# Down projections and w_o by halves of the tokens, down weights kept in SBUF, beta moved to the key's token, one v_new for both scan directions

## The chip, the cores and the metric

The kernel runs on the eight cores of one Trainium2 chip. The cores do not exchange data: cores 0 and 1 take one latent sequence of 1024 tokens each, cores 2 to 5 take four context sequences of 256 tokens each, and cores 6 and 7 repeat the work of two of those (their output is not used). All run the same program. The metric is the device time of the slowest core in microseconds.

## The reference

One layer, then a final RMSNorm. Model width 1024, FFN width 2816, 8 heads of 128.

```python
def _swiglu(x, wg, wu, wd):
    return (jax.nn.silu(x @ wg) * (x @ wu)) @ wd

x = x + 0.5 * g1 * _swiglu(_modulate(_rmsnorm(x, p['norm_ffn1']), sh1, sc1), ...)
mix, s_f, s_b = _mixer(_modulate(_rmsnorm(x, p['norm_mix']), sh2, sc2), ...)
x = x + g2 * mix
x = x + 0.5 * g3 * _swiglu(_modulate(_rmsnorm(x, p['norm_ffn2']), sh3, sc3), ...)
```

The mixer has a gated convolution branch and a bidirectional gated DeltaNet branch, both merged by `w_o`. In the DeltaNet, per chunk and direction:

```python
tmat = lower + eye                      # lower = (k*beta) k^T * decay, strictly lower
rhs = [v * beta, k * beta * exp(gc)]
u, w = triangular_solve(tmat, rhs)
v_new = u - w @ s
o = q_dec @ s + a_intra @ v_new
s = s * g_last + k_dec.T @ v_new
```

The kernel takes chunks of 128 tokens, so a head has 8 scan steps per direction. The first v_new of the backward direction belongs to the last chunk.

## The kernel before, in words

Activations lie transposed, 128 channels on the partitions and 1024 tokens along them: `xT` is the residual stream (f32, 8 tiles), `uT` the normed and modulated input of the matmuls (bf16). A half is 512 tokens, one PSUM bank; a pair of banks is `pst[i]`, and `bank(6)` and `bank(7)` take the column sums of the norms. Instructions are written out by hand for each engine; each engine runs its own in order, and named semaphores (`Sig`) tie them. `q.wait_ge(*sig.at(key))` waits until the step of that key is done.

The program runs in stages (us in the profile below): start, position table and first norm (0 to 62); gate/up 0 with the adaLN vectors between (62 to 242); down 0 (242 to 320); norm (to 333); qkv with convolution taps (to 445); eight heads of the mixer (to 928), where head h's matmuls are interleaved with the scan of head h-1; the tail with the last scan, the output projections and `w_o` (to 1031); norm; gate/up 1 (1042 to 1194), down 1 (to 1272), final norm and output.

A norm: VectorE adds a projection's result to `xT` (L1086, `x_update`), ScalarE squares it (L795), TensorE sums the squares over the channels with a matrix of ones (L361, L367), ScalarE makes 1/rms by Ln and Exp (L802, L804), VectorE multiplies by it and by the scale (L1076), ScalarE adds the shift and writes `uT` (L812). In `down` (L412) the loop runs over the eight output tiles j, inside over both halves; the sums of tile j-2 follow tile j. In `w_o` (L755, in `tail`) it is the same with 8 matmuls per half in place of 22. All norm work after the last tile stands between this projection and the next.

After a norm the first matmuls of gate/up (L397 to L402) and of qkv (L500) do half 0 of three groups and then half 1 of the three.

Weights are f32 in HBM and become bf16 in the DMA. They go through a ring of four slots (`RING`), in the order of a list of chunks, each 128 x 4096 (a down chunk 128 x 2816), in eight transfers issued by GpSimd at L1439. GpSimd waits for the matmuls that last read the slot, then issues. Its queue is in order, so a chunk that waits holds those behind it. The down chunks are chunks of the ring like the others. In the first FFN the adaLN chunks 4 to 9 stand between the gate/up chunks, since their vectors are needed only later.

The scan of head h-1: TensorE multiplies w by the state (L655), VectorE makes v_new for each direction (L1272: PSUM times -beta, plus u), TensorE multiplies k by v_new (L662) and makes the output (L671, L672), VectorE updates the state (L1284 on even steps; on odd steps L1289 in f32 for the state output, then L1293 to bf16). u comes from the solved matrix times v, times beta, in L1266.

Of the kernel before, what the change touches and what calls it, by code (L numbers as in the profile page):

```python
# [54 lines left out]
def build_nc(final):  # L55
# [31 lines left out]
    with ExitStack() as es:  # L87
# [54 lines left out]
        yT = arena[:, 0:16384].bitcast(F32).rearrange("p (a n) -> p a n", a=8)  # L142
# [35 lines left out]
        uv = [tiles8(carve(1024, home="x")) for d in range(2)]  # L178
# [71 lines left out]
        ld_c = [sig(f"const_in{i}") for i in range(5)]  # L250
        ld_x = [sig(f"x_in{i}") for i in range(8)]
# [61 lines left out]
        add_down(0, 0, 8)  # L313
# [30 lines left out]
        def _(e):  # L344
# [34 lines left out]
            def gu_half(l, ft, m, half):  # L379
                r = slot(("gu", l, ft // 2))  # L380
                ps = pst[(2 * ft + m) % 3]
                for c in range(8):
                    if ft == 0 and m == 0:
                        q.wait_ge(*(u_odd if l == 0 and c % 2 else u_done).at((2 * l, c, half)))
                    o = (m * 8 + c) * 256 + (ft % 2) * 128
                    i = e.matmul(ps[:, half * 512:(half + 1) * 512], lhsT=r[:, o:o + 128], rhs=uT[:, c, half * 512:(half + 1) * 512], start=(c == 0), stop=(c == 7))  # L386
                return i

            def free_pair(l, n):
                if n >= 3:  # L390
                    q.wait_ge(*(sg, hm)[(n - 3) % 2].at((l, (n - 3) // 2)))

            def gate_up(l, f0, f1):
                for ft in range(f0, f1):
                    q.wait_ge(*loaded(("gu", l, ft // 2)))
                    if ft == 0:
                        gu_half(l, 0, 0, 0)  # L397
                        gu_half(l, 0, 1, 0)
                        gu_half(l, 1, 0, 0)
                        gu_half(l, 0, 0, 1).then_inc(*g_mm.up((l, 0)))  # L400
                        gu_half(l, 0, 1, 1).then_inc(*u_mm.up((l, 0)))
# [1211 lines left out]
```

## Time and profile before

| | us |
|---|---|
| three runs | 1296.91, 1350.66, 1294.41 (median 1296.91) |
| profiled execution | 1294.12 |
| span of the slowest core in it (core 1) | 1292.6 |
| spans of the eight cores | 1287.5 to 1292.6 |
| TensorE busy | 1087.3 (84%) |
| VectorE busy | 630.4 (49%) |
| ScalarE busy | 502.5 (39%) |
| GpSimd busy | 422.8 (33%) |

The span runs from the first to the last instruction of the core. The device time is 1.5 us longer. A busy share is a mean over stages with different limits, so the rows are read stage by stage. The clock shown in a window is the TensorE clock that was granted, as a part of 2.4 GHz; 0.50 is 1.2 GHz.

### The profile page before, as it was taken

What the parts mean: (1) busy time and instruction counts of PE and PEld (TensorE: products, weight loads), DVE (VectorE), ACT (ScalarE), POOL (GpSimd) and SP (SyncE); (2) the same over time, 40 slices, a digit from 0 to 9 for tenths busy, and PEclk for the clock granted to TensorE, in tenths of its full rate; (3) what the DMA queues carried; (4) which work ended last, traced back from release to release, by engine and by line L of the source; (5) the groups of instructions that cost most, each with busy time, mean ns of one, the idle gap of its engine ahead of it and who ended that gap; (6) DMA issues with size and microseconds to landing.
All of it is one profiled execution on the core that took longest, in us unless ns stands there. A gap on an engine that the chain in (4) does not pass through costs nothing.

```text
span 1292.6 us, 22746 instructions; the slowest of 8 cores (1287.5 to 1292.6 us)
## 1 busy us (share of the span) xinstructions
PE 1087.3 (84%) x8198; PEld 553.8 (43%) x8198; DVE 630.4 (49%) x1191; ACT 502.5 (39%) x721; POOL 422.8 (33%) x797
## 2 busy tenths in 40 slices
PE   1299949999889678888888878787889989999994
PEld 0144424444344344545353535454544434444441
DVE  4511101111778574869696877777557341111114
ACT  3311101101898745556465656465511341111111
POOL 5524362334230314141424334241513212322410
PEclk9999969999899779999999999999999989999997
DMA  9986996587472235170707163433589545664733
GB/s 199 161 109 81 135 134 75 68 131 115 67 91 26 23 48 64 33 89 14 90 16 89 21 82 37 65 47 44 74 115 197 69 60 67 79 75 45 78 35 131
DMA packets 116030, 102.77 MB, mean 80 GB/s; under 512 B 16208, under 2 KB 110672, under 8 KB 115920
## 3 DMA queue, kind: packets, MB, share of 16 engines
q0 software_dynamic: 100368, 79.94, 51.1%
q1 hardware_dynamic: 15552, 21.36, 5.1%
q8 instruction: 69, 1.13, 0.4%
q14 instruction: 41, 0.34, 0.1%
HBM read 168.57 MB, written 12.58 MB: 140 GB/s over the span
## 4 chain that ended last, share of the span: by engine, by line
PE 65%; DVE 11%; ACT 9%; issue 9%; DMA 4%; POOL 2%; DVEq 0%; ACTq 0%; POOLq 0%
PE ps L386 24%; PE ps L425 12%; PE ps L554 9%; DMA t_ring<-w_ada 3%; PE ps L372 2%; PE ps L723 2%; PE ps L755 2%; POOL t_ring L1439 2%; PE ps L454 2%; PE ps L620 2%; PE ps L612 1%; PE ps L583 1%; PE ps L580 1%; DVE t_scr L1178 1%; DVE t_arena L1260 1%
## 5 line engine op out<-in xcount | busy, mean ns | idle before, releaser
L386 PE MATMUL ps<-t_uT,t_ring 128*128 128x512 bf16 x1408 | 315.3, 387 | 16.6 <-DMA t_ring<-w_gu 6.2
L386 PEld LDWEIGHTS ps<-t_uT,t_ring 128*128 128x128 bf16 x1408 | 139.5, 99 | 191.0 <-issue 36.5
L554 PE MATMUL ps<-t_uT,t_ring 128*128 128x512 bf16 x736 | 184.6, 396 | 21.7 <-ACT t_xT L937 10.3
L1093 DVE TENSOR_TENSOR t_arena<-t_scrb,ps 128x1024 bf16<-128x1024 bf16 x44 | 53.7, 1221 | 262.9 <-PE ps L386 245.9
L425 PE MATMUL ps<-t_arena,t_ring 128*128 128x512 bf16 x704 | 153.9, 379 | 0.0
L1439 POOL DMA_DIRECT2D t_ring<-w_gu x176 | 93.1, 612 | 166.6 <-PE ps L386 95.9
L827 ACT ACTIVATE t_scrb<-ps 128x1024 bf16<-128x1024 f32 x44 | 45.1, 1024 | 263.9 <-PE ps L386 263.8
L1463 POOL COPY t_arena<-t_cb 128x256 bf16<-128x256 bf16 x80 | 44.0, 577 | 274.2 <-PE ps L620 274.2
L795 ACT ACTIVATE t_scrb<-t_xT 128x512 bf16<-128x512 f32 x64 | 37.4, 623 | 209.4 <-PE ps L361 121.0
L554 PEld LDWEIGHTS ps<-t_uT,t_ring 128*128 128x128 bf16 x736 | 68.4, 100 | 100.0 <-issue 39.0
L1439 POOL DMA_DIRECT2D t_ring<-w_down x128 | 67.7, 569 | 127.3 <-PE ps L386 84.3
L1086 DVE SCALAR_TENSOR_TENSOR t_xT<-ps,t_modx,t_xT 128x512 f32<-128x512 f32 x48 | 36.1, 751 | 148.7 <-PE ps L425 131.3
L425 PEld LDWEIGHTS ps<-t_arena,t_ring 128*128 128x128 bf16 x704 | 68.9, 98 | 83.1
L454 PE MATMUL ps<-t_uT,t_ring 128*128 128x512 bf16 x384 | 92.2, 392 | 5.9 <-ACT t_uT L812 5.6
L1439 POOL DMA_DIRECT2D t_ring<-w_ada x144 | 76.8, 623 | 49.8 <-PE ps L386 46.5
L974 ACT ACTIVATE t_arena<-ps 128x512 bf16<-128x512 f32 x80 | 44.5, 595 | 67.8 <-PE ps L612 67.4
L967 ACT ACTIVATE t_arena<-ps 128x512 f32<-128x512 f32 x64 | 37.4, 600 | 81.5 <-PE ps L584 81.4
L1260 DVE TENSOR_TENSOR t_arena<-ps,t_cb 128x512 bf16<-128x512 f32 x96 | 61.4, 681 | 8.9 <-PE ps L601 8.9
L454 PEld LDWEIGHTS ps<-t_uT,t_ring 128*128 128x128 bf16 x384 | 36.7, 99 | 51.5 <-issue 13.9
L977 ACT ACTIVATE t_arena<-ps 128x512 bf16<-128x512 f32 x96 | 52.4, 607 | 10.6 <-PE ps L620 10.6
L361 PE MATMUL ps<-t_scrb,t_cb 128*128 128x512 bf16 x56 | 19.1, 436 | 30.6 <-ACT t_scrb L795 30.4
L655 PE MATMUL ps<-t_arena,t_xT 128*128 128x128 bf16 x128 | 17.4, 217 | 31.1 <-DVE t_arena L1284 13.8
(213 smaller groups left out, 1658.7 us busy)
## 6 DMA issues: line engine op xcount, KB each, us to landing
t_ring<-w_gu POOLq DMA_DIRECT2D x176, 128.0 KB, 7.1
t_ring<-w_ada POOLq DMA_DIRECT2D x144, 128.0 KB, 7.7
t_ring<-w_down POOLq DMA_DIRECT2D x128, 88.0 KB, 4.3
t_ring<-w_cxab POOLq DMA_DIRECT2D x64, 128.0 KB, 9.7
t_ring<-w_qkv POOLq DMA_DIRECT2D x48, 128.0 KB, 8.2
t_xT<-xT SPq DMA_DIRECT2D x8, 512.0 KB, 19.3
x_s<-t_xT SPq DMA_DIRECT2D x8, 512.0 KB, 4.7
t_ring<-w_zg POOLq DMA_DIRECT2D x64, 64.0 KB, 4.3
```

The costliest lines, as they stand in the source:

```text
L386: i = e.matmul(ps[:, half * 512:(half + 1) * 512], lhsT=r[:, o:o + 128], rhs=uT[:, c, half * 512:(half + 1) * 512], start=(c == 0), stop=( ...
L425: i = e.matmul(pst[(44 + j) % 3][:, half * 512:(half + 1) * 512], lhsT=r[:, ft * 128:(ft + 1) * 128], rhs=hT[:, ft, half * 512:(half + 1) ...
L454: m_ = e.matmul(pst[i % 3][:, half * 512:(half + 1) * 512], lhsT=r[:, o + c * 128:o + (c + 1) * 128], rhs=uT[:, c, half * 512:(half + 1) * ...
L554: m_ = e.matmul(b, lhsT=r[:, part * 1024 + c * 128:part * 1024 + (c + 1) * 128], rhs=uT[:, c, cols], start=(c == 0), stop=(c == 7))
L795: e.activation(out=scrb[j % 2][:, c], in_=xT[:, j, c], func=AF.Square).then_inc(*nsq.up((k, j, half)))
L827: e.activation(out=scrb[ft % 2][:], in_=pst[(2 * ft) % 3][:], func=AF.Silu).then_inc(*sg.up((l, ft)))
L974: e.activation(out=blocks(Rm[d], b, d), in_=bank(2 * d + 1 - lv % 2).rearrange("p (t n b) -> p t n b", t=8, b=b), func=AF.Identity).then_i ...
L977: e.activation(out=blocks(RT[d], b, 1 - d), in_=bank(2 * d + lv % 2).rearrange("p (t n b) -> p t n b", t=8, b=b), func=AF.Identity).then_i ...
L1093: e.tensor_tensor(out=hT[:, ft, :], in0=scrb[ft % 2][:], in1=pst[(2 * ft + 1) % 3][:], op=ALU.mult).then_inc(*hm.up((l, ft)))
L1260: e.tensor_tensor(out=blocks(Mh[d], b, d), in0=bank(2 * d + lv % 2).rearrange("p (t n b) -> p t n b", t=8, b=b), in1=blocks(over(merge[d][ ...
L1439: e.dma_start(out=ring[s][:, c * width // 8:(c + 1) * width // 8], in_=src[:, c * width // 8:(c + 1) * width // 8]).then_inc(*w_in_slot[s] ...
L1463: e.tensor_copy(out=stale(Mh[d], MERGE[lv], d), in_=stale(over(identb, 8), MERGE[lv], d)).then_inc(*aside.up((h, d, lv + 1)))
```

## The change

1. **Halves.** `down` and `w_o` loop over m = 0..15, half 0 of the eight tiles and then half 1, in six single banks. The column sums are taken by half (`half_sum`), two places behind. VectorE (`update_and_norm`) and ScalarE (`norm`) do the norm of half 0 between the x updates and squares of half 1. The final norm writes in place into `xT`, half by half, and is stored from there.
2. **Down weights.** The eight down chunks leave the ring. They have a place of their own in the arena (`wdn`), are loaded at L1485 between the gate/up chunks, and stay until the projection is over.
3. **First groups.** Gate/up does half 0 of six groups and then half 1 of the six, in single banks. Qkv does half 0 of three groups, then the row matmuls (beta and decay columns) of half 0, and the same for half 1.
4. **Beta.** u and w are taken without the row factor beta; the factor goes to the key's token, in the exponents `KE`, `Q4[1]` and `Q4[3]` and so in k, the solved matrix and A. u becomes a plain copy, v_new is u minus the product.
5. **Scan.** v_new of both directions is one VectorE operation, and so is the cast of the state on odd steps.

```diff
+        wdn = arena[:, 22528:45056].rearrange("p (j n) -> p j n", j=8)
...
             def gate_up(l, f0, f1):
+                if f0 == 0:
+                    for half in range(2):
+                        for n in range(6):
+                            if half:
+                                q.wait_ge(*(hm if n % 2 else sg).at((l, n // 2, 0)))
+                            elif l:
+                                q.wait_ge(*xup.at((1, 2 + n, 1)))
+                            s_ = u_mm if n % 2 else g_mm
+                            gu_half(l, n, half, first_bank(n)).then_inc(*s_.up((l, n // 2) if half else (l, n // 2, 0)))
...
+            def half_sums(k, m):
+
+                for n in ([6, 7] if m == 8 else [] if m in (0, 1, 9) else [m - 2]):
+                    half_sum(k, n)
...
             def down(l, k):
+                for m in range(16):
+                    half, j = m // 8, m % 8
+                    q.wait_ge(*ld_dn[j].at(l))
+                    if m < 6:
+                        q.wait_ge(*(hm.at((l, 20)), sg.at((l, 21)), hm.at((l, 21)))[m // 2])
                     else:
+                        q.wait_ge(*xup.at((k, (m - 6) % 8, (m - 6) // 8)))
+                    for ft in range(NFT):
+                        q.wait_ge(*hm.at((l, ft)))
+                        i = e.matmul(down_bank(l, m), lhsT=wdn[:, j, ft * 128:(ft + 1) * 128], rhs=hT[:, ft, half * 512:(half + 1) * 512],
+                                     start=(ft == 0), stop=(ft == NFT - 1))
+                    i.then_inc(*dn_mm.up((l, j, half)))
+                    half_sums(k + 1, m)
+                half_sum(k + 1, 14)
+                half_sum(k + 1, 15)
...
+            def norm(k):
+
+                for j in range(NT):
+                    square(k, j, 0)
+                rstd_of(k, 0)
+                square(k, 0, 1)
+                square(k, 1, 1)
+                for j in range(NT):
+                    if k < 3:
+                        apply(k, j, 0)
+                    if j % 2:
+                        square(k, 2 + j // 2, 1)
+                square(k, 6, 1)
+                square(k, 7, 1)
+                rstd_of(k, 1)
...
+            def update_and_norm(k):
+
+                for j in range(NT):
+                    x_update(k, j, 0)
+                x_update(k, 0, 1)
+                x_update(k, 1, 1)
+                for j in range(NT):
+                    normed(k + 1, j, 0)
+                    if j % 2:
+                        x_update(k, 2 + j // 2, 1)
+                x_update(k, 6, 1)
+                x_update(k, 7, 1)
+                for j in range(NT):
+                    normed(k + 1, j, 1)
...
-                    e.tensor_tensor(out=uv[d], in0=t8(pst[d]), in1=colv(2, d * 8 + h), op=ALU.mult).then_inc(*u_dve.up((h, d)))
+                    e.tensor_copy(out=uv[:, d * 8:d * 8 + 8, :], in_=t8(pst[d])).then_inc(*u_dve.up((h, d)))
...
+                e.tensor_tensor(out=vnew, in0=uv[:, n:16 - n:15 - 2 * n, :], in1=bank(7)[:, 0:256].rearrange("p (d n) -> p d n", d=2), op=ALU.subtract).then_inc(*vn_done.up((h, n)))
...
+            def load_down(l, j):
+                if l == 0:
+                    q.wait_ge(*u_done.at((0, 6, 1)))
+                    q.wait_ge(*u_odd.at((0, 7, 1)))
+                else:
+                    q.wait_ge(*wo_mm.at((7, 1)))
+                for c in range(8):
+                    e.dma_start(out=wdn[:, j, c * 352:(c + 1) * 352], in_=w_down[l][j][:, c * 352:(c + 1) * 352]).then_inc(*ld_dn[j].up(l, 16))
+
+            for j in range(NT):
+                load_to(chunk_of[("gu", 0, 3 + j)] + 1)
+                load_down(0, j)
```

What stands on TensorE from the end of down 0 into qkv, before (L425 down, L361 and L367 sums, L454 qkv, L482 row matmuls):

```order
L425 MATMUL ps<-t_arena,t_ring 128x512 x44
L361 MATMUL ps<-t_scrb,t_cb 128x512 x4
L367 MATMUL ps<-t_scrb,t_cb 128x512 x2
L454 MATMUL ps<-t_uT,t_ring 128x512 x48
L482 MATMUL ps<-t_ring,t_uT 128x32 x64
```

And in the changed kernel, from group 12 of down 0 on (L438 down, L421 sums, L466 qkv, L495 row matmuls):

```order
L438 MATMUL ps<-t_arena 128x512 x22
L421 MATMUL ps<-t_scrb,t_cb 128x512
L438 MATMUL ps<-t_arena 128x512 x22
L421 MATMUL ps<-t_scrb,t_cb 128x512 x3
L466 MATMUL ps<-t_uT,t_ring 128x512 x24
L495 MATMUL ps<-t_ring,t_uT 128x32 x32
L466 MATMUL ps<-t_uT,t_ring 128x512 x24
L495 MATMUL ps<-t_ring,t_uT 128x32 x32
```

Six sums stood behind the last down matmul, three stand there now, and the row matmuls are split by the halves.

On VectorE, the x updates and the multiplications of the norm behind down 0, before (L1086 and L1076):

```order
L1086 SCALAR_TENSOR_TENSOR t_xT<-ps,t_modx,t_xT 128x512 x16
L1076 SCALAR_TENSOR_TENSOR t_scr<-t_xT,t_modx,t_rstd 128x512 x16
```

And in the changed kernel (L1097 and L1106), where the multiplications of half 0 stand between the x updates of half 1; the x updates of tiles 2 to 5 lie between pairs of multiplications (two such pairs are shown), and the last eight multiplications are half 1's:

```order
L1097 SCALAR_TENSOR_TENSOR t_xT<-ps,t_modx,t_xT 128x512 x10
L1106 SCALAR_TENSOR_TENSOR t_scr<-t_xT,t_modx,t_rstd 128x512 x2
L1097 SCALAR_TENSOR_TENSOR t_xT<-ps,t_modx,t_xT 128x512
...
L1106 SCALAR_TENSOR_TENSOR t_scr<-t_xT,t_modx,t_rstd 128x512 x2
L1097 SCALAR_TENSOR_TENSOR t_xT<-ps,t_modx,t_xT 128x512 x3
L1106 SCALAR_TENSOR_TENSOR t_scr<-t_xT,t_modx,t_rstd 128x512 x8
```

Eight of sixteen multiplications have moved ahead of the last two x updates. On GpSimd's queue, the loads of the first FFN before, from the adaLN chunks 4 and 5 on:

```order
L1439 DMA t_ring<-w_ada 128x512 x16
L1439 DMA t_ring<-w_gu 128x512 x24
L1439 DMA t_ring<-w_ada 128x512 x32
L1439 DMA t_ring<-w_gu 128x512 x32
L1439 DMA t_ring<-w_down 128x352 x64
```

And in the changed kernel, from the first down chunk on:

```order
L1485 DMA t_arena<-w_down 128x352 x8
L1467 DMA t_ring<-w_ada 128x512 x16
L1467 DMA t_ring<-w_gu 128x512 x8
L1485 DMA t_arena<-w_down 128x352 x8
L1467 DMA t_ring<-w_gu 128x512 x8
L1485 DMA t_arena<-w_down 128x352 x8
L1467 DMA t_ring<-w_gu 128x512 x8
L1485 DMA t_arena<-w_down 128x352 x8
L1467 DMA t_ring<-w_ada 128x512 x32
L1467 DMA t_ring<-w_gu 128x512 x8
L1485 DMA t_arena<-w_down 128x352 x8
```

The down chunks have moved from behind all gate/up chunks to places between them, four of them ahead of the adaLN chunks 6 to 9.

## Rows read from the trace of the kernel before

**Rows 1.** Page of the profile, part 4, the chain that ended last by engine.

```profile
PE 65%; DVE 11%; ACT 9%; issue 9%; DMA 4%; POOL 2%; DVEq 0%; ACTq 0%; POOLq 0%
```

**Rows 2.** Busy time by stage: us, per engine busy (xcount), granted clock, DMA share, GB/s written.

```profile
120.00:163.00 43.00, 43.00 (x260) 20.33 (x258) 7.62 (x9) 6.14 (x6) 21.14 (x40) 1.00 0.94 123
445.00:928.00 483.00, 397.76 (x4573) 237.81 (x4571) 350.99 (x741) 270.11 (x438) 162.86 (x305) 0.96 0.40 53
```

**Rows 3.** First restart: a chain row, then the timeline (start us, us, engine, line, operation).

```profile
291.09 9.50 PE ps L425 x44
...
320.28 1.03 PE L361 MATMUL ps<-t_scrb,t_cb 128*128 128x512 bf16 x4
320.55 0.75 DVE L1086 SCALAR_TENSOR_TENSOR t_xT<-ps,t_modx,t_xT 128x512 f32<-128x512 f32 x1 [4.00 <-PE ps L425]
320.97 1.15 ACT L795 ACTIVATE t_scrb<-t_xT 128x512 bf16<-128x512 f32 x2 [8.78 <-PE ps L361]
...
322.20 1.28 ACT L802 ACT_TABLE_LOAD   x1
323.50 0.69 ACT L802 ACTIVATE t_rstd<-ps,t_epsc 128x512 f32<-128x512 f32 x1
...
326.11 1.32 ACT L812 ACTIVATE t_uT<-t_scr,t_mod 128x512 bf16<-128x512 f32 x2
...
331.98 11.24 PE L454 MATMUL ps<-t_uT,t_ring 128*128 128x512 bf16 x42 [0.42 <-ACT t_uT L812]
...
337.44 1.39 ACT L812 ACTIVATE t_uT<-t_scr,t_mod 128x512 bf16<-128x512 f32 x2 [0.29 <-DVE t_scr L1076]
...
343.06 1.75 PE L482 MATMUL ps<-t_ring,t_uT 128*128 128x32 bf16 x64
```

**Rows 4.** Second restart and the following down projection, timeline.

```profile
1030.22 1.03 PE L361 MATMUL ps<-t_scrb,t_cb 128*128 128x512 bf16 x4
...
1194.09 12.25 PE L425 MATMUL ps<-t_arena,t_ring 128*128 128x512 bf16 x56
```

**Rows 5.** The end of the kernel, timeline.

```profile
1272.23 1.03 PE L361 MATMUL ps<-t_scrb,t_cb 128*128 128x512 bf16 x4
...
1277.23 10.69 DVE L1422 SCALAR_TENSOR_TENSOR t_arena<-t_xT,t_PT,t_rstd 128x512 f32<-128x512 f32 x16 [3.98 <-ACT t_rstd L804]
```

**Rows 6.** One head of the mixer, timeline of VectorE and TensorE, and a cast.

```profile
424.38 0.43 DVE L1338 CAST t_arena<-t_arena 128x512 bf16<-128x512 f32 x1
...
651.27 0.59 DVE L1272 SCALAR_TENSOR_TENSOR t_arena<-ps,t_colsT,t_xT 128x128 bf16<-128x128 f32 x2
...
654.80 0.27 PE L655 MATMUL ps<-t_arena,t_xT 128*128 128x128 bf16 x2 [1.60 <-DVE t_arena L1284]
...
658.58 0.48 DVE L1293 TENSOR_SCALAR t_arena<-t_arena,t_cl 128x128 bf16<-128x128 f32 x2
...
659.20 0.27 PE L655 MATMUL ps<-t_arena,t_xT 128*128 128x128 bf16 x2 [0.44 <-DVE t_arena L1293]
...
662.91 0.41 DVE L1299 TENSOR_TENSOR t_rstd<-t_rstd,ps 128x256 f32<-128x256 f32 x1
...
677.18 2.34 DVE L1266 TENSOR_TENSOR t_xT<-ps,t_colsT 128x1024 bf16<-128x1024 f32 x2
```

**Rows 7.** DMA in the first FFN: a window, and what TensorE waited for.

```profile
135.00:140.00 5.00, 5.00 (x25) 2.27 (x24) 1.22 (x1) 1.02 (x1) 2.20 (x5) 1.00 1.21 174
...
182.81 9.54 PE L386 MATMUL ps<-t_uT,t_ring 128*128 128x512 bf16 x37 [6.18 <-DMA t_ring<-w_gu]
```

**Rows 8.** Short idles of TensorE and the matmuls behind them, timeline.

```profile
366.39 0.34 PE L463 MATMUL ps<-t_cb,t_scrb 128*128 128x1 bf16 x8 [3.28 <-ACT t_scrb L870]
366.64 5.25 PE L454 MATMUL ps<-t_uT,t_ring 128*128 128x512 bf16 x16
...
423.04 0.61 PE L474 MATMUL ps<-t_cb,t_arena 128*128 128x128 bf16 x8 [2.47 <-ACT t_arena L877]
423.48 3.62 PE L454 MATMUL ps<-t_uT,t_ring 128*128 128x512 bf16 x16
```

More of the change, by code:

```diff
@@ new lines, in gate_up, with half_sum @@
+                for n in range(max(6, 2 * f0), 2 * f1):
+                    if n < 9:
+                        q.wait_ge(*hm.at((l, n - 6)))
+                    else:
+                        q.wait_ge(*(hm if (n - 3) % 2 else sg).at((l, (n - 3) // 2)))
+                    for half in range(2):
+                        i = gu_half(l, n, half, gu_pair(n)[:, half * 512:(half + 1) * 512])
+                    i.then_inc(*(u_mm if n % 2 else g_mm).up((l, n // 2)))
+            def half_sum(k, m):
+                half, j = m // 8, m % 8
+                q.wait_ge(*nsq.at((k, j, half)))
+                e.matmul(bank(6 + half), lhsT=onesb, rhs=scrb[j % 2][:, half * 512:(half + 1) * 512], start=(j == 0), stop=(j == 7)).then_inc(*nmm.up((k, j, half)))
@@ L797, in rstd_of @@
-            def rstd_of(k):
-                for half in range(2):
-                    c = slice(half * 512, half * 512 + 512)
-                    q.wait_ge(*nmm.at((k, NT - 1, half)))
-                    q.wait_ge(*const.at(1))
-                    e.activation(out=rstd[:, c], in_=bank(6 + half), func=AF.Ln, scale=1.0 / D, bias=epsc[:, 0:1]).then_inc(*rln.up((k, half)))
-                    q.wait_ge(*rln.at((k, half)))
-                    e.activation(out=rstd[:, c], in_=rstd[:, c], func=AF.Exp, scale=-0.5).then_inc(*rs.up((k, half)))
@@ L806, in apply, with square @@
-            def apply(k):
-                for half in range(2):
-                    c = slice(half * 512, half * 512 + 512)
+            def square(k, j, half):
+                c = slice(half * 512, half * 512 + 512)
+                q.wait_ge(*(x_pos.at(j) if k == 0 else xup.at((k - 1, j, half))))
+                if j >= 2:
+                    q.wait_ge(*nmm.at((k, j - 2) if k == 0 else (k, j - 2, half)))
+                e.activation(out=scrb[j % 2][:, c], in_=xT[:, j, c], func=AF.Square).then_inc(*nsq.up((k, j, half)))
@@ L1043, in _ @@
             out_rs(7)
-            for j in range(NT):
-                square(2, j)
-            rstd_of(2)
-            ffn(1, 2)
+            norm(2)
+            gate(1)
+            q.wait_ge(*hm.at((1, NFT - 1)))
+            norm(3)
         @block.vector
@@ L1089, in up, with x_update @@
-            def up(l, f0, f1):
-                for ft in range(f0, f1):
+            def x_update(k, j, half):
+                c, m = slice(half * 512, half * 512 + 512), half * 8 + j
+                if k == 1:
+                    q.wait_ge(*ld_x[j].at(1))
+                    q.wait_ge(*wo_mm.at((j, half)))
+                    ps = wo_bank(m)
+                else:
+                    q.wait_ge(*dn_mm.at((k // 2, j, half)))
+                    ps = down_bank(k // 2, m)
+                e.scalar_tensor_tensor(out=xT[:, j, c], in0=ps, scalar=modx[:, 24 + k * 8 + j:25 + k * 8 + j], in1=xT[:, j, c],
+                                       op0=ALU.mult, op1=ALU.add).then_inc(*xup.up((k, j, half)))
```

311 lines of the change are left out of this document (132 added, 179 removed).

## The prediction

> **What bounds the kernel now.** I read the page's chain first: 65% of it is TensorE, 11% VectorE, 9% ScalarE and 4% DMA [rows 1]. So an edit pays where TensorE stands still, and the busy time by stage shows where: it is full inside both FFNs (43.00 of 43.00 us in the stretch shown), but busy for only 397.76 of 483 us in the mixer, beside a VectorE that is busy for 350.99 [rows 2]. Next I read the timeline around each place where a projection ends and a norm stands between it and the next matmuls. There are three, and this change works on all of them.
>
> First restart (down projection 0 to qkv). The last down matmul ends at 320.28. Then in series: the x update (0.75 us), the squares (1.15 for two), their column sums, a table load of 1.28, Ln (0.69), Exp, and sixteen scale-and-shift pairs, of which ScalarE does the first at 326.11 and the last by 338.83, so 0.8 us each [rows 3]. TensorE gets one tile at a time, at half clock: 42 matmuls take 11.24 us from 331.98 [rows 3]. The 48 qkv matmuls and the 64 small row matmuls (1.75 us, from 343.06) are over at 344.8, 24.5 us after 320.28 [rows 3]. At full clock 44 matmuls take 9.50 us, 0.216 each [rows 3]; the work alone would be 12.1 us.
>
> Second restart (w_o to gate/up 1). w_o ends at 1030.22, down 1 starts at 1194.09, and between them stand 704 gate/up matmuls, 152.1 us at 0.216 [rows 3, 4]. Loss: 163.9 - 152.1 = 11.8 us.
>
> The end. Down 1 ends at 1272.23; sixteen output multiplies run from 1277.23 for 10.69 us, to 1287.9 [rows 5]; the span ends at 1292.6, 4.7 us later, with the last transfer. From 1272.23 that is 20.4 us.
>
> **The change, part by part.** All three get the same treatment: half 0 of the tokens is finished for all eight output tiles, then half 1, so that the norm of half 0 lies under the eight matmul groups of half 1 (8 x 22 x 0.216 = 38 us in a down projection, 8 x 8 x 0.216 = 13.8 us in w_o). Each half needs its own column sums. Thirteen now stand ahead of the last group, where ten stood: 3 x 0.216 = +0.65 us. Let E be the new end of the last group.
>
> After E, in units from E: semaphore 0.27 and x update 0.75, square 0.7, sum 0.4, hence about 2.3; Ln and Exp 0.7 each with their hand-overs, 3.8. The table load is gone here, since half 0 has already done it. The first scale-and-shift ends near 5.3 and the eighth at 11.1 [durations from rows 3].
>
> - First restart. TensorE waits about 1.4 us for its last sum, does 24 matmuls of half 0 (5.2 us) and the first row matmuls (0.9), to 8.4, waits for the eighth tile (11.1), and finishes the first group 0.2 later, the other 16 matmuls in 3.5 and the rows in 0.9: 15.7. With the 0.65 that is 16.4 against 24.5, 8.1 us. ScalarE's first qkv pass moves up by less: it needs only group 0, which ended at 339.8 and now ends at E+11.3, 7.3 us earlier. I take 7.7.
> - Second restart. The first gate/up pass now has six banks of half 0, 48 matmuls or 10.4 us, instead of three. It starts at E+2.3 and ends at E+12.7, when half 1 is ready (11.1). But the bank of the first group must be freed by a Silu, which stands on ScalarE behind the eight shifts and a table load of 1.28 as in [rows 3]: E+13.1. Loss 0.65 + 2.3 + 0.5 = 3.4 instead of 11.8: 8.4 us. VectorE here has 0.75 + 2 x 0.7 us per 3.5 us of two w_o groups, so x updates of half 1 keep up; if the interleaving held TensorE once, I'd lose 1 to 2 us.
> - The end. Exp ends at E+3.8, eight multiplies at 0.67 (10.69 / 16) reach E+9.2, plus 4.7: E+13.9, with the 0.65 14.5 against 20.4 [rows 5]. 5.9 us. Half 0 of the output is stored under half 1's matmuls.
>
> Scan. One v_new for both directions: a pair of 128-element operations takes 0.59, one two-input operation on 256 elements with a PSUM operand 0.41, so 0.18 less [rows 6]. The two state casts (0.48) become one over 256: below 0.43, which a cast of 512 takes, and not below half the pair, 0.24; I take 0.12 less [rows 6]. What it is worth: in each head VectorE works without a gap up to the two waits of 1.60 and 0.44 us in which TensorE stands for the state (654.80, 659.20) [rows 6]. Two v_new and two casts lie ahead of them: 0.6 us a head; behind 659.20 TensorE is the fuller engine and the rest is covered. Seven heads give 3.9, the last head under the convolution output another 0.5 (four casts): 4.4. Bounds: 0, if what VectorE gives back is taken by ScalarE's exponentials, and 9, if two more steps per head count. The solved u is now a plain copy; it reads the same 1024 PSUM elements as the 2.34 us pair [rows 6], and I leave it at nothing (0 to 0.2 us a head). The correction op by the beta column goes, one small add comes, both beside ScalarE's passes.
>
> Weights. Since halves use each down weight twice, all eight lie in the arena, loaded during gate/up, not in the ring. In the first FFN they go through the POOL queue between the chunks: 0.72 MB each, where a gate/up or adaLN chunk is 1.05 MB as written. The stretch 120 to 163 us already writes 5.3 MB at 123 GB/s with a share of 0.94 [rows 2]; behind it lies a load wait that ends at 182.81 [rows 7]. Two down chunks now fall into it and a third just ahead: 1.8 MB more. At the 174 GB/s of a window with a full queue [rows 7] the 7.1 MB take 41 us and delay nothing; at 123 GB/s they take 58, 15 late. The first is nearer, since the share of 0.94 has gaps between lone chunks. The adaLN chunks behind the wait are issued only when TensorE frees the ring, so a backlog of some 6 us overlaps their own start. I take 1.5 us lost, 0 to 8. In the second FFN 14.2 MB in 163 us, 87 GB/s, stay under the rate shown.
>
> The page DMA: Bandwidth & Descriptors of the Trainium skill (Bandwidth) puts the limit for one core at about 358 GB/s of HBM reads; with f32 in HBM and bf16 in SBUF that is, as an estimate from the page's figure, 179 GB/s written. By that rule the first FFN would lose nothing and the sum would be 1.5 us better; the 123 GB/s at a share of 0.94 do not show that rate sustained.
>
> Waits that are added: every qkv or gate/up group of the first pass waits for the x update that read its bank; those were done at least two groups before. On SP only the spill of x moves, into half 1.
>
> Sum: 7.7 + 8.4 + 5.9 + 4.4 - 1.5 = 24.9 us. The profiled execution took 1294.1 us (span 1292.6), hence 1269.2; the median shown, 1296.9, lies 2.8 above it. I say 1270.5.
>
> **Rivals.**
> 1. The clock falls. A half-clock stretch costs as much as it lasts, halved. After 3.28 us idle, 16 matmuls took 5.25 us instead of 3.62; after 2.47 us they took 3.62 [rows 8]. The new waits are 1.4 us and then 2.7 in pieces of 0.6, so I expect full clock; if it falls at both restarts, each costs about 2 us: 1274.5. The page TensorE: Matmul & The Clock Gate (HAM oscillation — how this bites in real kernels) warns that a wait in every group can bring the throttle back each time. By that rule the result would be this rival's.
> 2. The down loads are not hidden in the first FFN, 7 us lost instead of 1.5: 1276.
> 3. Slower than before. The loads in the second FFN starve TensorE: 14.2 MB must pass before down 1. It decides below 76 GB/s, where they need 188 us instead of 163 and eat all 24.9; at 70 GB/s (203 us) 1309. Against it: 123 GB/s [rows 2].
> 4. More: the scan gives 9 and the loads cost nothing: 1264.
> 5. The overlap does not come about in w_o, since VectorE and ScalarE alternate over eight tiles in 13.8 us: 4 us less, 1274.
>
> **How the numbers follow.** Forecast as worked out 0.52 (own range 1265 to 1276); rivals 1: 0.13, 2: 0.12, 3: 0.04, 4: 0.14, 5: 0.05. Leaving out rival 3 and the outer ends of 2 and 4 gives 1261 to 1281. Two per cent, about what a measurement of this kernel can tell from no change, is 1271.0: half of the forecast's own case and rival 4 lie below, 0.43; slower by over 2% is rival 3 at its worse end, 0.03; within 0.54.
>
> **What would show it.** The first full qkv matmuls 5 to 8 us closer behind the last down matmul, with 24 matmuls run within 9 us of it; the two restarts each about 8 us shorter; the last output multiply 9 us behind the last down matmul; a head of the mixer 0.5 us shorter with waits at L655's successor near 1.3 and 0.2; the load wait that ended at 182.81 no later than 186. It is wrong if TensorE waits for a down or gate/up weight anywhere else, or if the last sum of half 0 comes late and TensorE waits in the middle of a down projection.

## The result, and the profile after

| | before | after |
|---|---|---|
| median of the runs taken together | 1297.08 us | 1281.93 us |
| ratio, 95% interval | | 0.9887 (0.9870 to 0.9904) |
| profiled execution, span of its slowest core | 1292.6 us | 1280.7 us |
| spans of the eight cores | 1287.5 to 1292.6 | 1269.9 to 1280.7 |

Two of the six runs behind each median were in a slower state, and the ratio is taken over the others. The change is faster by 1.1%, about 15 us, so inside the two per cent to which the forecast gave 0.54; the forecast was 24.9 us on its own base, 1270.5, and 1281.93 lies just above its range of 1261 to 1281. Two of its five terms came out near their size, one missed by 1 us, and two failed. The first restart, in the timeline of the slowest core (answers to [rows 3]; start us, us, engine, line, operation):

```profile
326.68 0.59 PE L421 MATMUL ps<-t_scrb,t_cb 128*128 128x512 bf16 x2
...
328.62 0.38 PE L421 MATMUL ps<-t_scrb,t_cb 128*128 128x512 bf16 x1 [1.35 <-ACT t_scrb L802]
328.96 5.34 PE L466 MATMUL ps<-t_uT,t_ring 128*128 128x512 bf16 x24
...
334.13 0.95 PE L495 MATMUL ps<-t_ring,t_uT 128*128 128x32 bf16 x32
...
337.33 0.38 PE L466 MATMUL ps<-t_uT,t_ring 128*128 128x512 bf16 x1 [0.63 <-ACT t_uT L815]
...
337.99 3.83 PE L466 MATMUL ps<-t_uT,t_ring 128*128 128x512 bf16 x17 [0.29 <-ACT t_uT L815]
338.47 1.12 ACT L880 ACTIVATE t_scr<-ps,t_PT 128x1024 f32<-128x1024 f32 x1 [0.62 <-PE ps L466]
...
341.66 0.95 PE L495 MATMUL ps<-t_ring,t_uT 128*128 128x32 bf16 x32
```

The rows show the order that was forecast: 1.35 us of waiting, 24 matmuls of half 0 in 5.34 us, which is full clock, the row matmuls, the short waits for the tiles of half 1, and the second row matmuls over at 342.6, 15.9 us behind the last down matmul (24.5 before). The second restart and the end (answers to [rows 4, 5]):

```profile
1032.59 0.59 PE L421 MATMUL ps<-t_scrb,t_cb 128*128 128x512 bf16 x2
1034.53 0.38 PE L421 MATMUL ps<-t_scrb,t_cb 128*128 128x512 bf16 x1 [1.35 <-ACT t_scrb L802]
1034.87 5.34 PE L396 MATMUL ps<-t_uT,t_ring 128*128 128x512 bf16 x24
...
1187.50 2.75 PE L438 MATMUL ps<-t_arena 128*128 128x512 bf16 x12
...
1266.28 0.59 PE L421 MATMUL ps<-t_scrb,t_cb 128*128 128x512 bf16 x2
...
1270.21 5.39 DVE L1109 SCALAR_TENSOR_TENSOR t_xT<-t_xT,t_PT,t_rstd 128x512 f32<-128x512 f32 x8 [2.91 <-ACT t_rstd L810]
```

From the end of w_o to down projection 1 are 154.9 us, of which 152.1 are the 704 matmuls: 2.8 lost where 11.8 were. From the last down matmul to the end of the span are 14.4 us (20.4 before). Now the two stages that failed, busy time by stage (answers to [rows 2, 7]):

```profile
120.00:163.00 43.00, 43.00 (x258) 20.34 (x257) 7.67 (x8) 6.14 (x6) 29.64 (x56) 1.00 1.14 146
163.00:190.00 27.00, 5.18 (x135) 4.22 (x133) 1.56 (x3) 0.00 (x0) 25.02 (x49) 0.59 1.14 153
445.00:928.00 483.00, 398.00 (x4566) 237.95 (x4564) 340.68 (x657) 269.00 (x437) 159.46 (x304) 0.96 0.40 53
```

```profile
190.19 3.15 PE L396 MATMUL ps<-t_uT,t_ring 128*128 128x512 bf16 x7 [6.12 <-DMA t_ring<-w_gu]
```

The DMA share is the time of all packets against the window on 16 engines, so it can pass 1; I call the queue full from about 1.1 on. It is now 1.14 in both of the first windows, at 146 and 153 GB/s, and the wait that ended at 182.81 ends at 190.19, where the forecast had set 186 as the latest. In the mixer VectorE is busy for 10.3 us less (350.99 to 340.68) and TensorE is busy for as long as before. Nothing was gained by it.

To place the time I read eight marks from each core's timeline: where the gate/up, adaLN, down, mixer and convolution-output matmuls begin, and the last VectorE instruction. Medians over the eight cores, us; the mixer row is no finer than about 2 us, since a profile of the late loads of experiment 6, whose mixer is the same, has 476.2 there:

| stretch | before | after | forecast |
|---|---|---|---|
| start to first gate/up matmul | 62.1 | 63.7 | same |
| to adaLN chunk 6 | 100.3 | 100.1 | same |
| adaLN chunks 6 to 9 and the load wait | 19.8 | 23.9 | 21.3 |
| to down 0 | 58.3 | 57.6 | same |
| down 0, first restart, qkv | 202.5 | 195.8 | 194.8 |
| mixer, to the first tail matmul | 477.4 | 478.2 | 473.5 |
| tail, w_o, second restart, gate/up 1 | 271.8 | 265.5 | 262.9 |
| down 1 to the last multiply | 93.8 | 88.1 | 87.9 |

### The profile page after: what moved, and what is told of

Its sections match the earlier page's. It is cut to its first block, busy times and chain, and to the rows that moved or that the text cites. A ratio compares the mean times of both kernels' runs of the same rounds, so it can differ in the third digit from the quotient of the medians.

```text
span 1280.7 us, 22718 instructions; the slowest of 8 cores (1269.9 to 1280.7 us)
## 1 busy us (share of the span) xinstructions
PE 1081.4 (84%) x8198; PEld 554.3 (43%) x8198; DVE 618.3 (48%) x1101; ACT 505.3 (39%) x727; POOL 420.1 (33%) x797
## 3 DMA queue, kind: packets, MB, share of 16 engines
q8 instruction: 69, 1.13, 0.4%
## 4 chain that ended last, share of the span: by engine, by line
PE 66%; DVE 10%; ACT 9%; issue 8%; DMA 4%; POOL 2%; DVEq 0%; ACTq 0%; POOLq 0%
PE ps L396 24%; PE ps L438 12%; PE ps L569 10%; DMA t_ring<-w_ada 3%; PE ps L381 3%; PE ps L738 2%; PE ps L784 2%; POOL t_ring L1467 2%; PE ps L635 2%; PE ps L627 1%; DMA t_ring<-w_gu 1%; PE ps L598 1%; PE ps L595 1%; PE ps L466 1%; PE ps L616 1%
## 5 line engine op out<-in xcount | busy, mean ns | idle before, releaser
L396 PE MATMUL ps<-t_uT,t_ring 128*128 128x512 bf16 x1408 | 310.0, 383 | 13.6 <-ACT t_uT L842 7.0
L569 PE MATMUL ps<-t_uT,t_ring 128*128 128x512 bf16 x736 | 184.9, 397 | 22.9 <-ACT t_xT L957 10.3
L1138 DVE TENSOR_TENSOR t_arena<-t_scrb,ps 128x1024 bf16<-128x1024 bf16 x38 | 46.4, 1221 | 227.4 <-PE ps L396 227.4
L438 PE MATMUL ps<-t_arena 128*128 128x512 bf16 x704 | 156.2, 379 | 0.0
L855 ACT ACTIVATE t_scrb<-ps 128x1024 bf16<-128x1024 f32 x38 | 38.9, 1024 | 250.9 <-PE ps L396 250.9
L1503 POOL COPY t_arena<-t_cb 128x256 bf16<-128x256 bf16 x80 | 41.1, 542 | 278.1 <-PE ps L635 278.1
L438 PEld LDWEIGHTS ps<-t_arena 128*128 128x128 bf16 x704 | 68.9, 98 | 83.1
L1097 DVE SCALAR_TENSOR_TENSOR t_xT<-ps,t_modx,t_xT 128x512 f32<-128x512 f32 x48 | 36.0, 750 | 135.2 <-PE ps L438 122.0
L466 PE MATMUL ps<-t_uT,t_ring 128*128 128x512 bf16 x384 | 88.7, 384 | 1.2 <-ACT t_uT L815 0.9
L1485 POOL DMA_DIRECT2D t_arena<-w_down x128 | 69.9, 689 | 4.4 <-ACT t_uT L842 2.6
L1467 POOL DMA_DIRECT2D t_ring<-w_qkv x48 | 25.4, 572 | 124.8 <-PE ps L466 100.9
L466 PEld LDWEIGHTS ps<-t_uT,t_ring 128*128 128x128 bf16 x384 | 36.3, 99 | 43.2 <-issue 4.9
L670 PE MATMUL ps<-t_arena,t_xT 128*128 128x128 bf16 x128 | 17.4, 217 | 31.6 <-DVE t_arena L1321 13.7
## 6 DMA issues: line engine op xcount, KB each, us to landing
t_xT<-xT SPq DMA_DIRECT2D x8, 512.0 KB, 20.4
```

Of the source, the lines that this page charges most:

```text
L396: i = e.matmul(ps, lhsT=r[:, o:o + 128], rhs=uT[:, c, half * 512:(half + 1) * 512], start=(c == 0), stop=(c == 7))
L438: i = e.matmul(down_bank(l, m), lhsT=wdn[:, j, ft * 128:(ft + 1) * 128], rhs=hT[:, ft, half * 512:(half + 1) * 512], start=(ft == 0), stop ...
L466: m_ = e.matmul(pst[(i + 2) % 3][:, half * 512:(half + 1) * 512], lhsT=r[:, o + c * 128:o + (c + 1) * 128], rhs=uT[:, c, half * 512:(half ...
L569: m_ = e.matmul(b, lhsT=r[:, part * 1024 + c * 128:part * 1024 + (c + 1) * 128], rhs=uT[:, c, cols], start=(c == 0), stop=(c == 7))
L1138: e.tensor_tensor(out=hT[:, ft, :], in0=scrb[ft % 2][:], in1=gu_pair(2 * ft + 1)[:], op=ALU.mult).then_inc(*hm.up((l, ft)))
L1467: e.dma_start(out=ring[s][:, c * width // 8:(c + 1) * width // 8], in_=src[:, c * width // 8:(c + 1) * width // 8]).then_inc(*w_in_slot[s] ...
```

## The experiments

In the code shown, the `then_inc` calls and the waits that follow an edit elsewhere are left out. The runs were made on several chips, so a ratio is always to the kernel before on the same chip, and gains in us are taken from the ratios. The length of a head runs from its first multiplication by the state (L655, L670) to the next head's; an undisturbed head is one whose matmuls stay at full clock.

**1. The scan part taken back.** The merged operations, beta's new place and the plain copy of u were undone in the changed kernel:

```
-e.tensor_tensor(out=vnew, in0=uv[:, n:16 - n:15 - 2 * n, :], in1=bank(7)[:, 0:256].rearrange("p (d n) -> p d n", d=2), op=ALU.subtract)
+for d in range(2):
+    t = (n, 7 - n)[d]
+    e.scalar_tensor_tensor(out=vnew[:, d, :], in0=bank(7)[:, d * 128:(d + 1) * 128], scalar=col1(3, t, d * 8 + h), in1=uv[:, d * 8 + t, :],
+                           op0=ALU.mult, op1=ALU.add)
```

> The changed kernel with the scan part alone put back: beta in a multiply of the solved u, two v_new operations of 128 (0.34 us each), two casts of the state. Theory A (read from the two traces: the DVE time that the merge saves is not on the path of a head, since TensorE's longest wait for the state stayed at 1.6 us): the time stays within 1 us of the changed kernel's, ratio to before 0.988 to 0.990, and the mixer stretch stays at 477 to 479 us. Theory B (the forecast's scan term of 4.4 us was there, and the halves cost as much elsewhere in the mixer): 3.5 to 5 us slower than the changed kernel, ratio 0.991 to 0.993, and the mixer stretch grows to 482.

Ratio 0.9886 (0.9870 to 0.9903), where the changed kernel has 0.9887: theory A. The halves, less what the loads cost, are worth all that was won. The mixer stretch was 479.0.

**2. The scan part alone, in the kernel before.**

> The kernel before with the scan part alone: beta in the key's column, one v_new of 256, one cast, a plain copy of u; no halves, weights in the ring as before. Theory A (the scan part is worth nothing, since the second k-scaling multiply grows from 1.22 to 1.44 us beside GpSimd's copies and the merged cast waits for the second state write): ratio to before 0.999 to 1.002, undisturbed heads 59.4 us instead of 59.2. Theory B (the forecast's term): 4.4 us faster, ratio 0.9966.

Ratio 1.0019 (1.0009 to 1.0029), 2.4 us slower than before, at the end of theory A's bound. Its undisturbed heads are 59.4 or 59.5 us, as theory A has them. Its k-scaling multiply, by the view of one line:

```profile
L1224 DVE TENSOR_TENSOR t_xT<-t_arena,t_colsT x16: 1217/1219/1442, 468.6 to 893.5; 128x1024 bf16<-128x1024 bf16 x16
```

The three numbers are minimum, median and maximum in ns. In the kernel before the maximum of the same line is 1219 on core 2 and at most 1225 on any core. In the kernel here and in the changed one the second multiply takes 1.43 to 1.45 us in seven of the eight heads.

**Where the scan's time went.** TensorE's waits in the mixer, before (first fence, core 1) and after (second, core 2); per row the total, how often, and the longest:

```profile
PE ps L655 <- DVE t_arena L1284: 11.2, 7, 1.6
PE ps L655 <- DVE t_rstd L1303: 8.3, 6, 1.4
PE ps L655 <- DVE t_arena L1293: 3.4, 9, 0.4
```

```profile
PE ps L670 <- DVE t_arena L1321: 11.2, 7, 1.6
PE ps L670 <- DVE t_rstd L1339: 8.3, 6, 1.4
PE ps L670 <- DVE t_arena L1329: 3.5, 7, 0.5
```

Not one of the two waits that should shrink did. VectorE in front of the long one, timeline of the changed kernel:

```profile
590.17 0.41 DVE L1310 TENSOR_TENSOR t_arena<-t_xT,ps 128x256 bf16<-128x256 bf16 x1
590.50 1.22 DVE L1263 TENSOR_TENSOR t_arena<-t_arena,t_colsT 128x1024 bf16<-128x1024 bf16 x1
591.18 2.18 POOL L1503 COPY t_arena<-t_cb 128x256 bf16<-128x256 bf16 x2 [18.35 <-PE ps L635]
591.64 1.44 DVE L1264 TENSOR_TENSOR t_xT<-t_arena,t_colsT 128x1024 bf16<-128x1024 bf16 x1
593.00 0.59 DVE L1321 SCALAR_TENSOR_TENSOR t_arena<-t_arena,t_glc,ps 128x128 bf16<-128x128 bf16 x2
593.74 0.27 PE L670 MATMUL ps<-t_arena,t_xT 128*128 128x128 bf16 x2 [1.65 <-DVE t_arena L1321]
```

The same two engines in the kernel before:

```profile
592.73 2.50 POOL L1463 COPY t_arena<-t_cb 128x256 bf16<-128x256 bf16 x2 [19.25 <-PE ps L620]
593.37 1.22 DVE L1224 TENSOR_TENSOR t_xT<-t_arena,t_colsT 128x1024 bf16<-128x1024 bf16 x1
```

The merged v_new takes 0.41 us (the pair took 0.59), as forecast. But VectorE now reaches the second k-scaling multiply 0.46 us after GpSimd's copies have begun instead of 0.64, and the multiply takes 1.44 us instead of 1.22. So 0.18 was won and 0.22 lost. The page SBUF — State Buffer of the Trainium skill (SBUF: two separate sides) says that VectorE, in an operation with two SBUF inputs, and GpSimd, in one that reads SBUF, contend for one pair of ports, which whoever comes first holds for its whole instruction. The rows fit that. The multiply ahead (L1263) is under way when the first copy begins, and then one of two things happens. In the changed kernel the first copy is over after 0.82 us, 0.36 us into the second multiply, which pays 0.22 us, and the second copy ends behind it. In the kernel before, the first copy takes 2.14 us and ends only behind both multiplies, neither of which pays. Alone the pair of copies takes 0.75 us. The lead of the copy does not settle by itself which of the two happens, as experiment 8 shows.

**3. The copies held back.**

```
 for lv in range(1, 6):
+    if lv == 1 and h > 0:
+        q.wait_ge(*s_new.at((h - 1, 1, 2)))
```

> The changed kernel in which GpSimd's first pair of copies of a head waits until VectorE has written the state of step 2 (one more wait, nothing else). In the changed kernel these copies run beside the second k-scaling multiply, which takes 1.44 us there and 1.22 in the other cases. Theory A (this collision ate what the merged v_new gave): the multiply is back at 1.22, TensorE's wait of 1.6 us falls to about 1.35, each head is 0.2 us shorter, 1.5 us in all, 1280.5. Theory B: the multiply is back at 1.22 but the head keeps its length, since something else ends last: no gain. A third way: the merge of level 2 now waits for the copies and a head grows by up to 0.5 us, 3 us slower.

The multiply is back at 1.22 us everywhere (first fence, core 4, the slowest) and the wait fell (second fence, core 2, the same view as above):

```profile
L1264 DVE TENSOR_TENSOR t_xT<-t_arena,t_colsT x16: 1212/1215/1217, 467.0 to 890.5; 128x1024 bf16<-128x1024 bf16 x16
```

```profile
PE ps L670 <- DVE t_arena L1321: 9.6, 7, 1.4
```

11.2 to 9.6 us is the 0.2 us a head of theory A, and the shortest heads went from 59.4 to 59.2 us. The total, 0.9881 (0.9866 to 0.9896), cannot be told from 0.9887: the collision is shown by the rows, its price only within the noise of the time.

**4. The casts apart again.**

```
-q.wait_ge(*s_out.at((1, h * 4 + n // 2)))
-e.tensor_scalar(out=Sbf[n % 2], in0=So32, scalar1=cl[:, 5:6], scalar2=None, op0=ALU.mult)
+for d in range(2):
+    q.wait_ge(*s_out.at((d, h * 4 + n // 2)))
+    e.tensor_scalar(out=Sbf[n % 2][:, d, :], in0=So32[:, d, :], scalar1=cl[:, 5:6], scalar2=None, op0=ALU.mult)
```

> The changed kernel with the two state casts apart again (0.24 us each, the first free to run while the second state write ends), v_new still merged. Theory A: TensorE's wait for the cast falls from 0.50 us to 0.43, no more, since the single cast of 256 takes 0.35 us and starts 0.11 us behind the second state write. Theory B (the merged cast saves 0.12 us as forecast): the wait grows to 0.6.

```profile
PE ps L670 <- DVE t_arena L1330: 3.0, 7, 0.4
```

3.5 us with the merged cast, 3.0 with two, so theory A. The kernel was run once and is read for its rows alone. The single cast of 256 takes 0.35 us (L1329, 353 ns) against 0.48 for the pair, yet it can only start 0.11 us after the second state write has ended, while the first of two casts runs in that time.

**5. Both repaired.** Experiments 3 and 4 in one kernel, beside the changed kernel on the same chip:

> The changed kernel itself, as the measure for its companions on the same chip: ratio to before 0.9870 to 0.9904, the adaLN stage at 22 to 25 us, undisturbed heads 59.4 us.

> The changed kernel with v_new merged, the two state casts apart, and GpSimd's first pair of copies held back; everything else as changed. Theory A (both losses of the scan part are gone, so the merged v_new gives at last what it saves, 0.2 us in each head): undisturbed heads of 59.0 us, 2 to 3 us faster than the changed kernel. Theory B (v_new is not on the path at all): heads of 59.2 us as before the change and 1 to 1.5 us.

0.9881 (0.9867 to 0.9896) for the changed kernel again and 0.9864 (0.9845 to 0.9884) for the repaired one: 2.2 us apart, the intervals overlap. The mixer stretch went from 477.9 to 475.2 us, but it was 475.2 with the copies held back alone as well, so the two repairs do not show as a sum there. The shortest heads went from 59.4 to 59.0 or 59.2. By the heads the repaired merge is worth 0.2 us each, not 0.6; in the total this is not clear of the noise. The control's load stage took 21.7 us, just below the 22 to 25 expected, and its start 61.7, so the 63.7 of the first profile is not the change.

**6. The down weights of the first FFN, elsewhere in the queue.** Two places: all eight behind gate/up chunk 3 (shown), or, with 10 for 3 in the first added line, behind the last gate/up chunk.

```
-for j in range(NT):
-    load_to(chunk_of[("gu", 0, 3 + j)] + 1)
-    load_down(0, j)
+load_to(chunk_of[("gu", 0, 3)] + 1)
+for j in range(NT):
+    load_down(0, j)
```

> The changed kernel with the eight down weights of the first FFN issued in one piece behind the fourth gate/up chunk, so that they pass between about 65 and 105 us and not beside the adaLN chunks. Theory A (transfer rate: 1.8 to 2.9 MB more stood ahead of the chunks that TensorE waits for): the time from the first matmul of adaLN chunk 6 to the first of gate/up chunk 7 falls from 23.9 us (median of the cores) back to 20, the total by 3 to 4 us, 1278. Theory B (the wait of the adaLN stage is longer for a reason that has nothing to do with the down weights, such as traffic of the other cores): 23 to 25 us again and no gain. Danger: adaLN chunks 4 and 5 come late at 118 us, then a wait appears there.

> The changed kernel with the same eight loads all issued behind the last gate/up chunk of the first FFN, at about 185 us. Theory A: the stage of the adaLN chunks again takes 20 us instead of 23.9, 1278 in all, and since 5.8 MB at the 155 to 174 GB/s of the fullest windows take 34 to 38 us, the first down matmul at 245 does not wait. Theory B: 23 to 25 us again, no gain. A third way: the loads share the queues with gate/up chunks 8 to 10 and qkv chunk 0 and TensorE waits in 190 to 245 for what it no longer waits for before.

Late: 1274.04 us, ratio 0.9851 (0.9834 to 0.9867), 4.7 us below the changed kernel by the ratios, or 3.9 by its second measurement, 0.9881; the adaLN stage 19.9 us (18.1 to 20.8 over the cores), and behind that stage no wait for a load up to 300 us on any core, so theory A (its 1278 us stood on the first chip, where 0.9851 of 1297.08 is 1277.8). Early: 1303.09 us, ratio 1.0070 (1.0055 to 1.0085), slower than the kernel before by 9 us and than the late one by 28. The queue in the late placement, on its slowest core, while the adaLN chunks pass and then while the down weights do:

```profile
120.00:163.00 43.00, 43.00 (x260) 20.33 (x258) 7.62 (x9) 6.14 (x6) 21.14 (x40) 1.00 0.93 123
...
190.00:230.00 40.00, 40.00 (x187) 18.17 (x186) 7.33 (x6) 5.79 (x6) 38.52 (x74) 1.00 1.18 154
```

and in the early one, its slowest core, windows and then waits:

```profile
80.00:100.00 20.00, 20.00 (x94) 9.07 (x93) 2.64 (x4) 3.24 (x4) 20.00 (x40) 1.00 1.19 149
100.00:120.00 20.00, 20.00 (x94) 9.07 (x93) 3.66 (x3) 3.07 (x3) 11.20 (x22) 1.00 1.16 146
120.00:140.00 20.00, 2.68 (x68) 1.98 (x65) 1.39 (x2) 0.00 (x0) 8.46 (x16) 0.64 1.13 155
```

```profile
PE ps L363 <- DMA t_ring<-w_ada: 27.3, 3, 11.7
PE ps L396 <- DMA t_ring<-w_gu: 17.6, 3, 6.2
```

From 60 to 250 us that is 44.9 us of waiting for loads, where the kernel before has 16.9. The danger that the expectation named was the result: the share is 1.13 to 1.19 from 62 to 140 us, so the 5.8 MB, 38 us at 152 GB/s, stand ahead of adaLN chunks 4 and 5. My expectation that they would be through by 105 took 174 GB/s, the rate of the single 5 us window of [rows 7]. The long windows shown here with a full queue give 146 to 155. Over all cores of these kernels, windows of 40 us between 62 and 232 us in which the share is 1.1 or more give 135 to 161, while single windows of 5 us reach 184. The page DMA: Bandwidth & Descriptors of the Trainium skill (Bandwidth) has a limit of about 358 GB/s of HBM reads for one core, from which the forecast had estimated 179 GB/s written. No window of 40 us reaches that here, with eight cores at work. By that estimate the changed kernel's load stage should not have grown at all, and it grew by 1.9 and 4.1 us in two profiles.

**7. The output norm of a head by halves.** The output norm (out-norm) scales a head's result, and the next head's scan needs the PSUM pair in which it works. Heads of the mixer come in two lengths, before and after the change alike: about 59.3 and 61.1 us. Two heads of core 2 of the changed kernel, TensorE behind the wait for the out-norm multiply:

```profile
625.63 0.27 PE L670 MATMUL ps<-t_arena,t_xT 128*128 128x128 bf16 x2 [1.38 <-DVE t_rstd L1339]
...
625.75 1.89 PE L569 MATMUL ps<-t_uT,t_ring 128*128 128x512 bf16 x8
...
744.58 0.27 PE L670 MATMUL ps<-t_arena,t_xT 128*128 128x128 bf16 x2 [1.38 <-DVE t_rstd L1339]
...
744.70 3.57 PE L569 MATMUL ps<-t_uT,t_ring 128*128 128x512 bf16 x8
```

The same eight matmuls take 1.89 or 3.57 us after the same wait of 1.38: full or half clock, and 1.68 us is the whole difference between the heads. Of the 48 such waits on the eight cores 19 were followed by half clock, and 16 of 48 in the kernel before. So I split Ln, Exp and the multiply, the half in the bank that the next scan needs first, on top of the late loads:

```
+for half in (1, 0):
+    c = slice(half * 512, half * 512 + 512)
+    e.activation(out=ps[:, c], in_=ps[:, c], func=AF.Ln, scale=1.0 / 128, bias=epsc[:, 0:1])
+    q.wait_ge(*ho_act.at((h, "ln", half)))
+    e.activation(out=ps[:, c], in_=ps[:, c], func=AF.Exp, scale=-0.5)
```

> The kernel with the late down loads (1274.0), and the output norm of a head by halves of its tokens: Ln, Exp and the multiply first on the bank that the next head's scan needs, then on the other. In the kernel before it TensorE waits 1.38 us there in each of seven heads, and the eight matmuls behind that wait took 1.89 us in some heads and 3.57 (half clock) in the others, which is the whole difference between heads of 59.4 and 61.1 us. Theory A: the wait falls below 0.3 us, the clock stays, heads of 58 us each, 10 to 15 us faster, 1260 to 1264. Theory B: half clock comes from the 0.6 to 1.6 us waits before (there are several a head), so heads of 59 and 60 us remain and the gain is 5 us or less.

1267.29 us, ratio 0.9822 (0.9785 to 0.9858): 3.7 us below the late loads alone by the ratios, with intervals that overlap, and not 10 to 15. In the profiles the mixer stretch is 471.5 us against 476.2 and the stretch of the tail 262.4 against 265.5. The wait is gone from its place, and another of up to 1.3 us, for ScalarE's next copy, stands 1.5 us later; heads behind the first are 58.8 to 59.5 us, or 60.6 to 61.3 where the clock still falls. So it was theory B: TensorE's clock falls behind some of the other waits. (The wait of 1.38 us had been there in six heads, not seven; the last head's is the one of 2.62 us in the tail.)

**8. The best version, and the same with the old scan.** Late loads, the output norm by halves, and both repairs of the scan; then late loads and output norm with the scan as before.

> As the kernel with the split output norm, and with the two state casts apart and GpSimd's first pair of copies held until the state of step 2 is written. Expected by theory A of those parts: 1 to 2 us less than the split output norm alone. By the rival (another resource ends last in each head): the same time.

> Late down loads and the output norm by halves, with the whole scan part put back (two v_new, two casts, beta on u). Against the kernel with the same loads and norm that keeps the merged v_new with its two losses repaired (ratio 0.9788): by theory A, in which a merged v_new is worth 0.2 us a head once the collision is gone, this one is 1 to 2 us slower, 0.980; by theory B the same 0.979. Both are below the 0.9822 of the kernel whose scan is merged and not repaired.

0.9788 (0.9775 to 0.9801), 1264.44 us, with the repaired scan: 2.1% below the kernel before. It is 4.4 us below the split output norm alone, where 1 to 2 had been expected, but that kernel's interval is wide. With the old scan 0.9824 (0.9809 to 0.9839), where 0.980 at most had been expected, and a mixer stretch of 475.6 us against 470.8. That is 4.7 us by the ratios, yet not the price of v_new: the repaired kernel also holds GpSimd's copies back, and the one with the old scan does not. In it the second k-scaling multiply takes 1.43 us in four of the eight heads of every core, although its scan is the old one. Two heads of it on core 2, GpSimd's copies and the multiply:

```profile
640.87 1.00 POOL L1512 COPY t_arena<-t_cb 128x256 bf16<-128x256 bf16 x1 [19.48 <-PE ps L635]
641.51 1.43 DVE L1267 TENSOR_TENSOR t_xT<-t_arena,t_colsT 128x1024 bf16<-128x1024 bf16 x1
641.80 1.42 POOL L1512 COPY t_arena<-t_cb 128x256 bf16<-128x256 bf16 x1
...
700.15 2.14 POOL L1512 COPY t_arena<-t_cb 128x256 bf16<-128x256 bf16 x1 [19.07 <-PE ps L635]
700.79 1.22 DVE L1267 TENSOR_TENSOR t_xT<-t_arena,t_colsT 128x1024 bf16<-128x1024 bf16 x1
```

The copy has the same lead of 0.64 us in both. So the lead does not decide; the multiply is the longer one where the first copy gets through between the two multiplies. Part of the 4.7 us is the clock too: one head of the old scan takes 61.5 us or more on seven of the eight cores, and 59.0 or 59.1 in most of the other kernel's. How much is v_new, how much the copies and how much the clock stays open; the old scan with the copies held back was not run.

## Why the prediction was off

- **First restart**, 7.7 us forecast, 6.7 measured (202.5 to 195.8). Order and clock came as described; ScalarE's first qkv pass starts 11.8 us behind the last down matmul where 19.6 stood, 7.8 less, minus the 0.65 of extra sums 7.1. The last 0.4 was lost in the first qkv groups, not located further.
- **Second restart**, 8.4 forecast. Loss 2.8 + 0.65 = 3.45 instead of 3.4, so 8.35. The rival in which w_o's overlap fails did not come.
- **The end**, 5.9 forecast, 5.7 measured (93.8 to 88.1).
- **The step that failed most: "Two v_new and two casts lie ahead of them: 0.6 us a head".** One v_new lies ahead of the long wait, and its 0.18 us was taken by the k-scaling multiply that ran into GpSimd's copies. The other lies behind work of TensorE, so VectorE only waits longer (its idle time before L1321 and L1326 in the mixer is 27.5 us where 20.8 were ahead of L1284 and L1289). The trace of before already had the row that says so, in the head of [rows 6], ahead of the second wait:

```profile
658.05 0.61 DVE L1289 SCALAR_TENSOR_TENSOR t_arena<-t_arena,t_glc,ps 128x128 f32<-128x128 bf16 x2 [0.49 <-PE ps L662]
```

VectorE stood 0.49 us there, so it did not work without a gap up to both waits, as the prediction has it. The merged cast costs 0.07 us instead of saving 0.12. The term was 4.4; experiment 1 gives 0, to about 3 us either way by the two intervals, and experiment 2 gives -2.4. The bound of nothing had been named, its reason (ScalarE) was not the one that held, and a loss had not been bounded.
- **First-FFN loads: "I take 1.5 us lost, 0 to 8."** The mechanism was right, the size low: 1.9 to 4.1 us in the stage, 4 to 5 in the total when it was taken away, since the slowest core counts (25.9 us in the first profile, 20.8 with late loads). The mis-sized step is the rate, 174 GB/s from one window. At 146 the 7.1 MB take 49 us in a stretch of 43: 6 us late, less the overlap that had been counted.
- **What had no term.** In the tail, TensorE arrives 0.35 us earlier at the out-norm of head 7 and waits 2.62 instead of 2.27 us; of the sixteen matmuls behind it most run at half clock, 5.30 us for 3.62. The changed kernel (core 2), then core 3 of the kernel before:

```profile
928.04 0.27 PE L670 MATMUL ps<-t_arena,t_xT 128*128 128x128 bf16 x2 [2.62 <-DVE t_rstd L1339]
928.15 5.30 PE L381 MATMUL ps<-t_uT,t_ring 128*128 128x512 bf16 x16
...
925.73 0.27 PE L655 MATMUL ps<-t_arena,t_xT 128*128 128x128 bf16 x2 [2.27 <-DVE t_rstd L1303]
925.84 5.30 PE L372 MATMUL ps<-t_uT,t_ring 128*128 128x512 bf16 x16
```

That is 1.7 us on the slowest core, and the tail lost 2.0 us in the median over the cores, 0.3 of it not located. It does not take the longer wait: behind 2.27 us the clock fell on one core of eight in the kernel before but on seven of eight in experiment 1, and behind 2.62 us it fell on all eight of the changed kernel but on seven of eight with the late loads. Why it falls more often now stays open. With the output norm by halves the wait is 0.88 us, and the clock stayed on every core of the three kernels that have it. Rival 1 had put the fall at the two restarts, where the clock stayed at 1.00. The page TensorE: Matmul & The Clock Gate of the Trainium skill (HAM oscillation — how this bites in real kernels) warns of waits that bring the throttle back each time; at the restarts the trace does not agree, in the heads it came in some and not in others behind the same 1.38 us.

In us against the kernel before: restarts and end 6.7 + 8.35 + 5.7 = 20.8, mixer -0.8, tail -2.0, loads -1.9 to -4.1. That makes 14 to 16, and the ratios say 14.7 to 15.4. Of the 10 us that are missing from the forecast's 24.9, the scan is about half, the tail 2, the first restart 1 and the loads 0.4 to 2.6.

## What to carry to other kernels

Finishing half of the tokens first, so that the norm between two projections lies under the second half's matmuls, gave what its chain of durations promised at three places. Shortening operations on an engine that is not the bound gave nothing here, since the wait at the end of their chain did not shrink: look for what it will now run beside, and count a merged operation's later start against its shorter time. Size a burst of loads by the rate of a long window with a full queue, not by the best short one, and put it behind the chunks that something is waiting for: the same 5.8 MB cost nothing that the stages show behind the last gate/up chunk, 4 to 5 us more between the chunks and 28 us more ahead of them. And when two kernels are compared to price one edit, let them differ in that edit alone.

## What was not expected of the hardware

- With eight cores at work, full queues of weight loads gave 146 to 155 GB/s written per core in the long windows shown, at a DMA share of 1.13 to 1.19, where a window of 5 us in [rows 7] had shown 174.
- Two VectorE multiplies of two SBUF operands (128x1024) stand one behind the other, and a pair of GpSimd copies begins during the first. Either the first copy gets through between them (0.82 to 1.00 us) and the second multiply takes 1.43 to 1.45 us, or it ends behind both (2.14 us) and the multiply takes 1.22. With a lead of 0.46 us over the second multiply only the first case came, with 0.64 us both did. Alone the pair of copies takes 0.75 us.
- The clock fell in some heads and not in others behind the same wait of 1.38 us: eight matmuls in 1.89 or 3.57 us. In the tail it fell on some cores and stayed on others behind the same 2.27 us, and behind the same 2.62 us. [Rows 8] had shown full clock after 2.47 us and half clock after 3.28.
